# A streaming-encoder block on one core: the residual is turned without being scaled, and its tiles hold expert weights in between

## The diff under test

The rows are turned as they are, with no norm ahead of it. The norm's factor of each token and the gain come in later: the gain into the router's weights (`wr`) and into the gathered columns, the token's factor into the logits and into the copy of gate and up (`rs`, one more set of columns of the gates' product). `H` now holds the residual itself, so each tile of `X` takes a piece of 1 MB of weights of expert 1 or 0 once it has been turned and squared, and TensorE and VectorE bring its rows back out of `H` during blocks 1 and 2. Block 1 then reads its units 0 and 1 outside the ring, and units 0 and 1 of expert 2 take their slots in the ring at once. The columns of block 0 are split 18 to ScalarE, 22 to VectorE and 24 to GpSimd (28, 20, 16 before), those of block 1 all go to GpSimd (half before).

```diff
...
-BY_ACT = 28
-BY_DVE = 20
+BY_ACT = 18
+BY_DVE = 22
...
+            sp.wait_ge(h_turned, 40)
+            sp.dma_start(second_gate, expert_unit(1, 0)[:, 0:CHK]).then_inc(second_in, 16)
+            x_pieces = [expert_unit(1, 0)[:, CHK:2 * CHK], expert_unit(1, 1)[:, 0:CHK], expert_unit(1, 1)[:, CHK:2 * CHK],
+                        expert_unit(0, 5)[:, CHK:2 * CHK]]
+
+            def load_over_residual(t):
+
+                sp.wait_ge(h_turned, 44 + 4 * t)
+                sp.wait_ge(parts_done, 20 + 4 * t)
+                sp.dma_start(X[:, t, :], x_pieces[t]).then_inc(second_in if t < 3 else first_down_in, 16)
...
             for u in (1, 2, 0, 3, 4, 5):
+                if u == 0:
+                    load_over_residual(0)
+                    load_over_residual(1)
...
-            sp.wait_ge(h_turned, 56)
-            sp.dma_start(second_gate, expert_unit(1, 0)[:, 0:CHK]).then_inc(half_gate_in[0], 16)
+            load_over_residual(2)
+            load_over_residual(3)
             sp.wait_ge(slot_onehot, 1)
-            sp.dma_start(first_down[0], expert_unit(0, 5)[:, 0:CHK]).then_inc(first_down_in, 16)
+            sp.dma_start(first_down, expert_unit(0, 5)[:, 0:CHK]).then_inc(first_down_in, 16)
...
             sp.wait_ge(first_used, 2)
-            sp.dma_start(unit(0)[:, 0:CHK], expert_unit(1, 0)[:, CHK:2 * CHK]).then_inc(landed[unit_slot(0)], 16)
-            load_half(1, 1, 0)
-            sp.wait_ge(used, UE + 2)
-            load_half(1, 1, 1)
-            sp.wait_ge(gates_done, 1)
-            for n in range(2):
-                sp.dma_start(first_down[1 + n], expert_unit(0, 5)[:, CHK + n * 1024:CHK + (n + 1) * 1024]).then_inc(first_down_in, 16)
+            for u in range(2):
+                load_half(2, u, 0)
+            for u in range(2):
+                sp.wait_ge(used, UE + u + 1)
+                load_half(2, u, 1)
...
-            sp.dma_start(unit(0)[:, CHK:2 * CHK], expert_unit(2, 0)[:, CHK:2 * CHK]).then_inc(half_gate_in[1], 16)
-            sp.wait_ge(used, 2 * 6 + (UE - 6 + 1))
-            load_half(2, 0, 0)
-            load_units(2, 2, range(1, 6))
+            load_units(2, 2, range(2, 6))
...
-                    ins = g.tensor_copy(slots[:, :, j], H[:, :, ds(where[j], 1)].rearrange("p k n -> p (k n)"))
+                    ins = g.tensor_tensor(slots[:, :, j], H[:, :, ds(where[j], 1)].rearrange("p k n -> p (k n)"), gF[:, :], ALU.mult)
                 return ins
 
+            pool.wait_ge(small_in, 64)
             pool.wait_ge(first_ids, 1)
             pool.wait_ge(h_turned, 56)
             copy_columns(first_row[0:1, BY_ACT + BY_DVE:SLOTS], xsT[:, :, BY_ACT + BY_DVE:SLOTS]).then_inc(first_rows[0], 1)
-            copy_columns(first_row[0:1, SLOTS + 32:2 * SLOTS], xsT[:, :, SLOTS + 32:2 * SLOTS]).then_inc(first_rows[1], 1)
+            for half in range(2, 4):
+                part = slice(half * 32, (half + 1) * 32)
+                copy_columns(first_row[0:1, part], xsT[:, :, part]).then_inc(first_rows[1], 1)
...
-            def scaled_rows(t):
-                act.wait_ge(rstd_done, 10 + t + 1)
-                if t < 2:
-                    act.wait_ge(h_turned, 40)
-                else:
-                    act.wait_ge(h_turned, 4 * (t + 9))
-                for m in range(4):
-                    k = 4 * ((m + 2) % 4)
-                    a.activation(hs[:, t % 2, :].rearrange("q (k p) -> q k p", p=P)[:, k:k + 4, :],
-                                 X[:, t, :].rearrange("q (p k) -> q k p", k=KD)[:, k:k + 4, :], ACT.Copy,
-                                 scale=stat[:, 2, 10 + t:11 + t]).then_inc(rows_ready, 1)
...
-                             ACT.Copy).then_inc(gu_copied, 1)
+                             ACT.Copy, scale=rs[:, ds(b, 1)]).then_inc(gu_copied, 1)
...
-            for par, first, last in ((0, 0, BY_ACT), (1, 0, 32)):
-                _, where = nc.values_load_multi_w_load_instructions(
-                    first_row[0:1, par * SLOTS + first:par * SLOTS + last], engines=(mybir.EngineType.Activation,), min_val=0, max_val=S - 1,
-                    skip_runtime_bounds_check_because=CLAMPED)
-                for j in range(first, last):
-                    ins = a.activation(xsT[:, :, par * SLOTS + j], H[:, :, ds(where[j - first], 1)].rearrange("p k n -> p (k n)"), ACT.Copy)
-                ins.then_inc(first_rows[par], 1)
+            _, where = nc.values_load_multi_w_load_instructions(
+                first_row[0:1, 0:BY_ACT], engines=(mybir.EngineType.Activation,), min_val=0, max_val=S - 1,
+                skip_runtime_bounds_check_because=CLAMPED)
+            for j in range(BY_ACT):
+                ins = a.activation(xsT[:, :, j], H[:, :, ds(where[j], 1)].rearrange("p k n -> p (k n)"), ACT.Copy)
+            ins.then_inc(first_copied, 1)
 
             a.activation(PB[:, 7676:7677], eps[:, 0:1], ACT.Silu)
-            gate_act(0)
             act.wait_ge(table_ready, 1)
-            down_act(0, 0)
+            block_act(0, 0)
...
-                    v.tensor_tensor(H[:, 4 * b:4 * b + 4, t * P:(t + 1) * P], ps[:, b, :].rearrange("p (k n) -> p k n", n=P),
-                                    wide(gF[:, 4 * b:4 * b + 4].unsqueeze(2), P, 4, P), ALU.mult).then_inc(hT_ready, 1)
+                    v.tensor_copy(H[:, 4 * b:4 * b + 4, t * P:(t + 1) * P],
+                                  ps[:, b, :].rearrange("p (k n) -> p k n", n=P)).then_inc(hT_ready, 1)
...
+            def logits_scaled(t):
+
+                dve.wait_ge(rstd_done, 10 + t + 1)
+                return v.scalar_tensor_tensor(out=L[:, t, 0:NCOL], in0=ps[:, 4 + 2 * (t // 3), t * NCOL:(t + 1) * NCOL],
+                                              scalar=stat[:, 2, 10 + t:11 + t], in1=rbias[:, :], op0=ALU.mult, op1=ALU.add)
...
+            dve.wait_ge(router_in, 16 * (NG + 1))
+            v.tensor_tensor(wr, wr, wide(gF[:, :].unsqueeze(2), P, KD, NCOL), ALU.mult).then_inc(wr_scaled, 1)
...
-                ins = v.tensor_copy(xsT[:, :, BY_ACT + j], H[:, :, ds(where[j], 1)].rearrange("p k n -> p (k n)"))
-            ins.then_inc(first_rows[0], 1)
+                v.tensor_tensor(xsT[:, :, BY_ACT + j], H[:, :, ds(where[j], 1)].rearrange("p k n -> p (k n)"), gF[:, :], ALU.mult)
+            dve.wait_ge(first_copied, 1)
+            v.tensor_tensor(xsT[:, :, 0:BY_ACT], xsT[:, :, 0:BY_ACT], wide(gF[:, :].unsqueeze(2), P, KD, BY_ACT),
+                            ALU.mult).then_inc(first_rows[0], 1)
...
+            v.tensor_tensor(r["Bw"][:, :, TCOL:2 * TCOL].rearrange("p (k t) c -> p k t c", k=2),
+                            r["one"].rearrange("p (k t) c -> p k t c", k=2),
+                            wide(stat[:, 2, 10:10 + NT].unsqueeze(1).unsqueeze(3), P, 2, NT, TCOL), ALU.mult)
...
+            for rows in (slice(0, SLOTS), slice(SLOTS, P)):
+                v.tensor_copy(rs[rows, :], ps[0:SLOTS, 5, TCOL:2 * TCOL])
...
+            def rows_back(t):
+
+                for m, bank in enumerate(TURN_BANKS):
+                    dve.wait_ge(x_turned, 4 * t + m + 1)
+                    v.tensor_copy(X[:, t, :].rearrange("q (p k) -> q k p", k=KD)[:, 4 * m:4 * m + 4, :],
+                                  ps[:, bank, :].rearrange("p (k n) -> p k n", n=P)).then_inc(x_back, 1)
+
             dve.wait_ge(table_ready, 1)
             block_dve(0, 0, None)
+            rows_back(0)
+            rows_back(1)
             dve.wait_ge(tramp_ready, 1)
             block_dve(1, 1, None)
+            rows_back(2)
+            rows_back(3)
+            dve.wait_ge(x_back, 4 * NT)
...
-                    pe.wait_ge(rows_ready, 4 * t + m + 1)
+                    pe.wait_ge(x_added, 16 + 4 * (t + 1))
...
-                        ins = turn(ps[:, b, (k % 4) * P:(k % 4 + 1) * P], hs[:, t % 2, k * P:(k + 1) * P], ident[:, :])
+                        rows = X[:, t, :].rearrange("q (p k) -> q k p", k=KD)[:, k, :]
+                        ins = turn(ps[:, b, (k % 4) * P:(k % 4 + 1) * P], rows, ident[:, :])
...
-                    ins = mm(ps[0:SLOTS, 5, 0:TCOL], P_r[:, n, :].bitcast(F32), rq["Bw"][:, n, :], start=(n == 0),
+                    ins = mm(ps[0:SLOTS, 5, 0:2 * TCOL], P_r[:, n, :].bitcast(F32), rq["Bw"][:, n, :], start=(n == 0),
...
+                    half = ((second_gate, X[:, 0, :]), (X[:, 1, :], X[:, 2, :]))[u][kk // 4]
...
+            def turn_back(t):
+
+                for m, bank in enumerate(TURN_BANKS):
+                    if t > 0:
+                        pe.wait_ge(x_back, 4 * (t - 1) + m + 1)
+                    for k in range(4 * m, 4 * m + 4):
+                        ins = turn(ps[:, bank, (k % 4) * P:(k % 4 + 1) * P], H[:, k, t * P:(t + 1) * P], ident[:, :])
+                    ins.then_inc(x_turned, 1)
...
+                        if isinstance(b, int) and b in (1, 2) and c == 1 and kk in (0, 4):
+                            if b == 1 or kk == 4:
+                                turn_back(kk // 4 if b == 1 else 3)
...
```

(65 more changed lines are left out.)

## The computation

```python
def rmsnorm(x, g):
    x32 = x.astype(jnp.float32)
    y = x32 * lax.rsqrt(jnp.mean(x32 * x32, axis=-1, keepdims=True) + EPS)
    return (y * g.astype(jnp.float32)).astype(x.dtype)
...
x = x + hierarchical_moe(rmsnorm(x, ffn_norm_g))
...
# hierarchical_moe(h): each token takes one of 4 groups, then the best 2 of its 8 experts
g_logits = ht @ rg_w + rg_b
g_sel = jnp.argmax(g_logits, axis=-1)
e_all = jnp.einsum('td,gde->tge', ht, re_w) + re_b
...
gate = g_gate * jax.nn.softmax(top_v, axis=-1)
...
# one expert on the rows xb of its tokens
(jax.nn.silu(xb @ w_gate[e]) * (xb @ w_up[e])) @ w_down[e]   # 2048 -> 512 -> 2048
# each result times its gate, summed onto its token
```

## Where the time went without the edit

| | before |
|---|---|
| median time of 3 runs | 1632.35 us (1631.9 to 1635.38) |
| the profiled execution | 1631.62 us, span 1629.7 us |
| TensorE busy | 1517.8 us, 93% of the span |
| VectorE busy | 604.6 us, 37% |
| ScalarE busy | 365.5 us, 22% |
| GpSimd busy | 443.8 us, 27% |
| read from HBM | 466.99 MB |
| the last chain: TensorE, DMA, VectorE | 70%, 18%, 6% |

### One profiled run, no edit

The page is one execution under the profiler, slowest core; times in us unless marked ns, Lnnn a source line. Parts: engine busy times, 40 slices in busy tenths (PEclk is TensorE's granted clock), DMA queues, the critical chain, the costliest instruction groups (busy, mean ns, idle before and its releaser), DMA issues.

```text
span 1629.7 us, 22070 instructions
## 1 busy us (share of the span) xinstructions
PE 1517.8 (93%) x6992; PEld 848.6 (52%) x6992; DVE 604.6 (37%) x746; ACT 365.5 (22%) x702; POOL 443.8 (27%) x2170
## 2 busy tenths in 40 slices
PE   7999999999999999899899899889999889989998
PEld 7787777758887466633243333323433333333333
DVE  6755656662324433523133223313313313312324
ACT  6422334352222244421011110110011101011011
POOL 4470035420000000044243332422423324233220
PEclk9999999999999999999999999999999999999999
DMA  8332222262324111599999999999999999999997
GB/s 311 104 104 77 78 78 75 84 193 96 103 78 147 59 54 50 233 369 428 427 427 429 427 429 428 429 429 427 429 428 428 430 428 429 428 428 430 428 424 298
DMA packets 88849, 471.93 MB, mean 290 GB/s; under 512 B 4642, under 2 KB 42716, under 8 KB 62556
## 3 DMA queue, kind: packets, MB, share of 16 engines
q1 hardware_dynamic: 88232, 470.84, 71.1%
q0 software_dynamic: 464, 0.35, 0.4%
q10 hardware_dynamic: 100, 0.03, 0.0%
HBM read 466.99 MB, written 4.21 MB: 289 GB/s over the span
## 4 chain that ended last, share of the span: by engine, by line
PE 70%; DMA 18%; DVE 6%; ACT 2%; issue 2%; SPq 1%; POOL 1%; ACTq 0%; DVEq 0%
PE ps L2310 22%; DMA weight_ring<-in_expert_w_up_dram 17%; PE ps L2010 11%; PE ps L1884 10%; PE ps L2340 7%; PE ps L2267 6%; PE ps L2063 3%; DVE residual L1692 2%; PE ps L1846 1%; PE ps L2404 1%; DMA residual<-in_x_dram 1%; PE ps L2126 1%; ACT weight_ring L922 1%; PE ps L1939 1%; PE ps L2123 1%
## 5 line engine op out<-in xcount | busy, mean ns | idle before, releaser
L2310 PE MATMUL ps<-weight_ring,proj_buffer 128*64 128x512 f32 x2040 | 474.3, 605 | 41.0 <-DMA weight_ring<-in_expert_w_up_dram 39.6
L722 POOL COPY proj_buffer<-transposed_acts (+1 forms) x1968 | 300.0, 215 | 616.7 <-ACT proj_buffer L1104 480.1
L2310 PEld LDWEIGHTS ps<-weight_ring,proj_buffer 128*64 128x64 f32 x2040 | 159.1, 139 | 344.5 <-issue 282.3
L1692 DVE TENSOR_TENSOR residual<-ps,residual 128x1024 f32<-128x1024 f32 x128 | 150.8, 1220 | 248.8 <-PE ps L2267 248.2
L2340 PE MATMUL ps<-weight_ring,proj_buffer 128*64 128x512 f32 x944 | 209.2, 595 | 15.6 <-issue 13.6
L1708 DVE SCALAR_TENSOR_TENSOR y_low<-ps,proj_buffer,y_high 64x1024 fp32r<-64x1024 f32 x60 | 77.0, 1283 | 231.4 <-ACT y_high L1115 230.4
L2340 PEld LDWEIGHTS ps<-weight_ring,proj_buffer 128*64 128x64 f32 x944 | 71.2, 137 | 136.1 <-issue 133.6
L1115 ACT ACTIVATE y_high<-ps,proj_buffer 64x1024 fp32r<-64x1024 f32 x60 | 66.5, 1109 | 285.0 <-PE ps L2340 284.3
L1884 PE MATMUL ps<-mix_high,w_in_high 128*128 128x512 f32 x288 | 117.3, 407 | 1.4 <-issue 1.4
L1104 ACT ACTIVATE proj_buffer<-ps 128x512 f32<-128x512 f32 x32 | 19.1, 598 | 438.0 <-PE ps L2310 438.0
L1884 PE MATMUL ps<-mix_high,w_in_low 128*128 128x512 f32 x288 | 112.3, 390 | 0.0
(11 more groups left out here) (330 smaller groups left out, 1812.7 us busy)
## 6 DMA issues: line engine op xcount, KB each, us to landing
weight_ring<-in_expert_w_down_dram SPq DMA_DIRECT2D x62, 2048.0 KB, 15.1
weight_ring<-in_expert_w_up_dram SPq DMA_DIRECT2D x61, 2048.0 KB, 20.3
weight_ring<-in_expert_w_gate_dram SPq DMA_DIRECT2D x60, 2048.0 KB, 15.9
weight_ring<-in_w_in_dram SPq DMA_DIRECT2D x18, 1024.0 KB, 5.6
weight_ring<-in_w_out_dram SPq DMA_DIRECT2D x16, 1024.0 KB, 5.0
weight_ring<-in_xkv_w_dram SPq DMA_DIRECT2D x8, 1024.0 KB, 7.5
residual<-in_x_dram SPq DMA_DIRECT2D x8, 1024.0 KB, 12.6
weight_ring<-in_expert_w_gate_dram SPq DMA_DIRECT2D x7, 1024.0 KB, 10.6
```

What stands on the lines that cost most here:

```text
L722: ins = g.tensor_copy(slots[:, :, j], H[:, :, ds(where[j], 1)].rearrange("p k n -> p (k n)"))
L1692: v.tensor_tensor(part, ps[:, bank:bank + 2, :].rearrange("p b n -> p (b n)"), part, ALU.add).then_inc(signal, 1)
L2310: ins = mm(ps[side * SLOTS:(side + 1) * SLOTS, 0, :], xsT[:, k, par * SLOTS:(par + 1) * SLOTS], gate_up_weights(e, u, kk), start=(k == 0), ...
```

## On the chip

The kernel now needs 0.54% more time.

The changed kernel takes 1642.55 us (median of 5 runs, 1639.06 to 1643.1) against 1633.65 us for the kernel before in the same runs (1631.9 to 1635.38). The ratio is 1.0054, with a 95% interval of 1.0043 to 1.0066: it is slower, by about 9 us. The profiled execution took 1639.06 us, the fastest of the five, with a span of 1637.2 us against 1629.7.

What follows compares the result with a forecast made beforehand. The prediction took the experts' stage as bound by the weights' stream at 428 GB/s. Costs of 3.6, 1.5 and 0.8 us made 5.9 later, less 2 won: 3.9; it forecast 1636.5 us, range 1632.5 to 1642.

Steps and rivals of the forecast that it cites:

- the early weights: Four pieces loaded before the experts start, 9.8 us of stream: expected to be given back, 3.5 us at most won.
- the first expert matmul: Start of the experts' stage, at 692.15 us before: forecast some 1.5 us later because of GpSimd's larger share of the gather.
- later waits: TensorE's waits for weights, first long one at 785.87 us before: said to hide the other two turns back.
- starting the empty queue: Restart of the weights' stream after it runs dry: said to lose again some 1.5 us of the 3.5 won.
- the wider gates' product: Added work ahead of the end of block 1's gate and up: forecast to add about 0.8 us.
- the 15 us: How far ahead of the end of block 1's gate and up, 731.4 us before, the stream was to run dry.
- GpSimd's 24 columns: In the gather, 24 products in place of 16 copies that took 2.42 us: forecast to need perhaps 5 us.
- the two turns inside block 1: Two turns back of 16 matmuls ahead of the end of gate and up, 1.78 us each: 3.6 us later.
- The first turns save nothing on this path: The first turns, ahead of the experts: claimed to bring no saving on the path to the end, size nothing.

## Review

### Why the prediction was right in its direction and too small

The prediction said slower, 1636.5 us with 1642 us as its upper end; measured were 1642.55 us against 1633.65 us before. Its sum had 5.9 us of costs less 2 us won by the early weights, 3.9 us of loss where there are about 9. Two steps failed: it put the first expert matmul 1.5 us later, and the new gather (the copying of block 0's 64 columns by three engines, ahead of the first expert matmul) cost 5.2 us; and it let later waits hide two of the four turns back (TensorE bringing the residual's rows back out of `H`), so that it charged 3.6 us, and the four cost 5.7 to 6.9 us.

**The main cause of the outcome.** The experts' stage is bound by the stream of weights, which runs at 428 GB/s to the end, and the ring of buffers caps how far the stream can be ahead. The four pieces of 1 MB in the residual's tiles fill the chip sooner, and then the stream stands still until block 1's gate and up frees the next slot: it moved nothing from 730 to 740 us, and the next load was issued at 739.4 us, 21 us after the one before it. So most of the 9.8 us that the pieces put ahead was lost again: alone, with neither turns back nor the new gather, they made the kernel 1.4 us faster by the medians (1631.72 for 1633.09 us) and 2.6 us by the ratio of 0.9984. The costs of the change, on the other hand, were paid nearly in full, as the stream can't start again before that point, and had no store of loads behind it until about 800 us. Taking out the turns back alone gave 6.9 us back by the medians and 5.7 by the ratios (1635.67 us), the old gather alone 5.2 us by both (1637.39 us), and both together 10.8 and 11.4 us. Some 11 us of costs less some 2 us won are the 9 us measured.

The profiled executions agree. Block 1's gate and up ended 8.0 us later than before (739.4 for 731.4 us): from the moment when the numbers of block 0's tokens were ready it took 9.4 us more (54.3 us for 44.8), and the numbers came 1.4 us earlier. Up to 740 us the stream lost 14.4 us and from 740 to 800 us another 3.2 us; less the 9.8 us put ahead this is 7.8 us, and the spans differ by 7.5 us.

**Right: the early weights are mostly given back.** The prediction said that 3.5 us at most are won and some 1.5 us of them lost in starting the empty queue. The kernel with the pieces alone, in which the wider gates' product (0.6 us) is also paid, won 1.4 to 2.6 us, so the pieces are worth some 2 to 3 us, for the 2 us of the sum. In the changed kernel the stream moved 254 GB/s from 740 to 742 us and 401 GB/s from 742 to 744 us, so from the issue at 739.39 us the start cost some 1.5 us. Too long were the 15 us for which the stream was to run dry ahead of 731.4 us: with the pieces alone it was dry from about 726 to 736.1 us, some 10 us, 4.7 of them because the point itself came that much later in this execution.

**Wrong in size: the first expert matmul "some 1.5 us later".** The prediction timed GpSimd's 24 columns, for which it took 5 us (they took some 5.3), and took VectorE's share as harmless. From the token numbers to the first matmul it is 8.83 us for 5.59, 3.2 us more, and VectorE set it: its first column came 5.36 us after the numbers instead of 1.79. With two of its 22 columns moved to ScalarE it came after 1.79 us again, GpSimd's columns set the start, and the first matmul stood 7.27 us after the numbers, 1.7 us later than before: this is the term that the prediction had. Plain copies in place of VectorE's multiplications, or a later table load on ScalarE, left the 5.36 us as they were. What costs VectorE 3.6 us with 22 columns and not with 20 was not found.

**Not in the prediction: the clock.** TensorE waited 4.44 us for the gather and its next 32 matmuls took 8.59 us for 7.09, at a granted clock of 0.79 from 692 to 700 us; with a wait of 2.78 us they took 7.09. So the gather's term was 3.2 + 1.5 = 4.7 us, not 1.5. The six executions in which TensorE waited 4.3 to 6.0 us all had slower first matmuls (8.5 to 10.1 us), the four with waits of 1.1 to 2.8 us had none. The Trainium skill says on its page "TensorE: Matmul & The Clock Gate", section "What's actually happening", that an idle TensorE runs at 1.2 GHz and a busy one at 2.4; the slower matmuls behind the longer wait agree with it. A wait is not the whole of it: in three executions block 0's down took 8.7 to 8.8 us for 7.09 as well, in two of them at a granted clock of 0.66 from 714 to 719 us, with waits ahead of it of 0.9 and 1.0 us, nearly those of the kernel before (0.7 and 1.0), and why is open.

**Wrong: "later waits hide the other two turns back".** The prediction charged only the two turns inside block 1, 3.6 us. It took TensorE's first long wait for weights, near 786 us in the kernel before, for one that stands in the changed kernel too. But that wait came of the stream's place behind TensorE, and in the changed kernel the stream starts again from nothing at 739 us, so that until 800 us the stream waits for TensorE and not the other way round: the first such long wait on the last chain begins at 852 us, and the stream lost 3.2 us between 740 and 800 us, where without the turns it lost nothing. With the turns back moved behind block 1 the next load was issued 3.3 us earlier, at 736.1 us, and the kernel still took 1644.13 us: the stream dropped to 369, 389 and 340 GB/s in the windows up to 800 us. Of the 7.6 us that the four turns take 5.7 to 6.9 us were paid; some 2 us went into later waits for weights, which were 2.4 us longer in total (33.2 for 30.8 us) without the turns.

**About right: the wider gates' product**, 0.8 us in the prediction: from the first 32 matmuls to the start of down it is 11.88 us for 11.28, 0.6 us. With the two turns (4.1 us with what stands around them) the sum up to the end of block 1's gate and up is 3.2 + 1.5 + 0.6 + 4.1 = 9.4 us.

**"The first turns save nothing on this path"** was not shown false. The turns of 16 matmuls took 1.87 us for 1.78, and the token numbers came at 685.1 to 689.0 us in the nine executions of kernels that turn the rows unscaled, for 686.6 us in the one of the kernel before: no saving shows above that spread.

### What to carry to other kernels

A load that is issued earlier helps only until the buffers are full: count on from the gap that it fills to the next wait for a buffer, and see how far the stream was behind that wait before. A stream that has caught up with its consumer has lost its store, and for as long as that lasts the consumer's own work is the critical path, so later waits seen in the old trace hide little of new work. Where a gather is split over engines, time each engine from the moment its indices are ready, not only its columns.

### What the runs showed of the hardware

VectorE's start of a gather jumped from 1.79 us after its token numbers with 20 register-addressed columns to 5.36 us with 22, the same in every trace of either kind (four with 20, six with 22), with copies or with multiplications. ScalarE had 18 columns in all of those with 22, and 20 or 28 in the others, so the two counts are not told apart. From the token numbers to its first column ScalarE with 18 to 28 and GpSimd with 16 to 24 needed 1.5 to 2.1 us. A GpSimd multiplication of 128x16 elements took 0.18 us where VectorE ran copies or nothing beside it (24 in 4.40 us), and a copy 0.15 us (16 in 2.42 us). Side by side with VectorE's multiplications GpSimd's kept that rate (with the columns split 20, 20 and 24: 13 of GpSimd in 2.38 us and 18 of VectorE in 2.15 us, from 687.3 to 689.7 us). The Trainium skill's page "GPSIMD Engine Reference", section "Engine selection", puts GpSimd's operations with two inputs at about half the speed of VectorE's and those with one input near its rate; VectorE's own multiplications took 0.13 us a column (7 in 0.93 us), so at this small size the two are nearer to each other than that.
